# The last gate group of a two-layer trunk, cut into two halves of tokens instead of two halves of channels

**Trace summary.** One profiled execution on the slowest core, in us unless ns is written; L12 is line 12 of the kernel. 1 busy time (PEld: TensorE's weight loads), 2 busy tenths in 40 slices (PEclk: granted clock), 3 DMA queues, 4 the chain that ended last, 5 costly groups with the idle time before them and its releaser, 6 DMA issues.

```text
span 2324.9 us, 36441 instructions
## 1 busy us (share of the span) xinstructions
PE 2303.3 (99%) x12830; PEld 2016.2 (87%) x12830; DVE 1511.6 (65%) x1802; ACT 1225.7 (53%) x1524; POOL 82.0 (4%) x99
## 2 busy tenths in 40 slices
PE   8999999999999999999999999999999999999997
PEld 7899998888888888888888888888888888888887
DVE  8899876556556555678767666666456556555676
ACT  7875754445445435456666566554345345345454
POOL 0048000000000000000000000000000000000000
PEclk9999999999999999999999999999999999999999
DMA  8563765655655655655555555556656655655643
GB/s 256 183 188 122 226 183 193 209 175 189 208 181 181 210 187 181 200 188 174 181 179 168 172 168 171 182 181 207 191 181 199 195 184 193 194 185 195 190 152 120
DMA packets 366809, 431.40 MB, mean 186 GB/s; under 512 B 13312, under 2 KB 299136, under 8 KB 366720
## 3 DMA queue, kind: packets, MB, share of 16 engines
q1 hardware_dynamic: 366432, 429.97, 58.4%
q10 hardware_dynamic: 288, 0.23, 0.0%
HBM read 428.05 MB, written 2.10 MB: 185 GB/s over the span
## 4 chain that ended last, share of the span: by engine, by line
PE 87%; DVE 8%; ACT 2%; DMA 2%; issue 1%; SPq 0%; DVEq 0%; ACTq 0%
PE ps L513 32%; PE ps L710 30%; PE ps L519 16%; DVE Z L1870 3%; PE ps L511 2%; DVE spl L1404 2%; PE ps L518 1%; DMA raw<-in_w_in 1%; PE ps L556 1%; PE ps L557 1%; PE ps L558 1%; ACT spl L928 1%; PE O L691 0%; DVE pp L1682 0%; PE Z L665 0%
## 5 line engine op out<-in xcount | busy, mean ns | idle before, releaser
L1404 DVE TENSOR_TENSOR spl<-raw,spl 128x1024 fp32r<-128x1024 f32 x793 | 951.1, 1229 | 573.0 <-ACT spl L928 567.8
L928 ACT ACTIVATE spl<-raw 128x1024 fp32r<-128x1024 f32 (+1 forms) x801 | 822.2, 1055 | 681.9 <-PE ps L710 342.3
L513 PE MATMUL ps<-XA,spl 128*128 128x512 f32 x1792 | 455.8, 393 | 7.9 <-DVE spl L1642 7.0
L513 PE MATMUL ps<-XB,spl 128*128 128x512 f32 x1760 | 462.8, 393 | 0.0
L513 PEld LDWEIGHTS ps<-XA,spl 128*128 128x128 f32 x1792 | 318.9, 189 | 59.4 <-issue 7.8
L710 PE MATMUL ps<-spl,XA 128*128 128x512 f32 x1536 | 349.7, 389 | 0.0
L710 PE MATMUL ps<-spl,XB 128*128 128x512 f32 x1536 | 349.7, 389 | 0.0
L513 PEld LDWEIGHTS ps<-XB,spl 128*128 128x128 f32 x1760 | 305.8, 188 | 42.4
L710 PEld LDWEIGHTS ps<-spl,XA 128*128 128x128 f32 x1536 | 287.8, 188 | 59.5
L710 PEld LDWEIGHTS ps<-spl,XB 128*128 128x128 f32 x1536 | 287.8, 188 | 59.5
L519 PEld LDWEIGHTS ps<-XB,spl 128*128 128x128 f32 x1760 | 259.2, 190 | 31.1
(11 more groups left out here) (210 smaller groups left out, 1735.3 us busy)
## 6 DMA issues: line engine op xcount, KB each, us to landing
raw<-in_w_up SPq DMA_DIRECT2D x256, 512.0 KB, 4.1
raw<-in_w_down SPq DMA_DIRECT2D x256, 512.0 KB, 4.9
raw<-in_w_qkv SPq DMA_DIRECT2D x96, 512.0 KB, 4.5
raw<-in_w_gate SPq DMA_DIRECT2D x64, 512.0 KB, 4.5
raw<-in_w_in SPq DMA_DIRECT2D x63, 512.0 KB, 4.8
raw<-in_w_out SPq DMA_DIRECT2D x32, 512.0 KB, 4.5
raw<-in_w_o SPq DMA_DIRECT2D x32, 512.0 KB, 4.6
raw<-in_w_proj SPq DMA_DIRECT2D x8, 512.0 KB, 5.2
```

What stands on the lines that cost most here:

```text
L513: pe.matmul(ps[:, b + o, :], w[:, q, 0, c], x[:, kt, :, :], start=start, stop=False)
L928: return act.activation(out, in_, ACT.Copy, scale=scale)
L1404: dve.tensor_tensor(s[:, :, 1, :], raw[:, m % NRAW, :, :], s[:, :, 0, :].bitcast(F32), ALU.subtract).then_inc(lo_ready, 1)
```

**Old kernel.**

| what | us |
|---|---|
| profiled execution | 2326.66, span 2324.9, granted TensorE clock 0.998 |
| TensorE busy | 2303.3 (99%) |
| first half's products begin (L775) | 2299.59 |
| first half's sums leave PSUM (ScalarE L928) | 2305.54 |
| first half's squares done (ScalarE L1090) | 2308.71 |
| VectorE takes the second half's sums (L1610) | 2311.17 |
| scaling of `h` (VectorE L2081), four pieces | begins 2315.89, 4.61 busy |
| end of the last scaling | 2320.50 |
| two loads whose runs in memory are 512 bytes, 512 KB each (w_rg_a, w_rg_x) | 4.9 and 5.6 to landing |
| loads of w_in in the same stretch, runs of 1,024 bytes, 512 KB each | 5.0 to landing |

**Computes.**

```python
for i in range(DEPTH):            # 2
    ...
    gate = jax.nn.sigmoid(rms_norm(h, norm_ple_g[i]) @ w_ple_gate[i])   # 2048 x 2048
    h = h + (p[i] @ w_ple_proj[i]) * gate
return rms_norm(h, norm_f_g)
```

**Change tried.** The last group's first half is now tokens 0 to 127 of all 256 channels, and its second half tokens 128 to 255. In the first half a matmul has 256 columns (128 tokens, high and low) or 128; in the second all matmuls have 128 columns, 96 of them. The halves lie in different PSUM banks. The first half's statistics (`last_stats(0)`) and spread stand in TensorE's order between the second half's products, ahead of its third and its fourth chunk of weights. The scaling and the output go by halves of tokens: two of the three pieces of the first half right behind its spread, the third behind the second half's squares. Six output transfers take the place of four, with runs of 512 bytes in memory instead of 1,024.

```diff
 LAM_STEPS = 17
-OUT_PIECES = ((0, 2), (2, 6), (6, 11), (11, 16))
+OUT_PIECES = ((0, 4), (4, 10), (10, 16))
 SUMMED = tuple(k for k in range(C_GLU + 17, C_OUTB, 2) if (k - C_GLU - 17) % 8 < 6)
...
             mlp(1, C_MLP1)
             square(C_GATE1, w_gate[1])
-            for q, (t0, t1) in enumerate(OUT_PIECES):
-                sp.wait_ge(out_ready, q + 1)
-                sp.dma_start(outT[t0 * P:t1 * P, :].rearrange("(t p) n -> p t n", p=P),
-                             h[:, t0:t1, :]).then_inc(stored, 16)
-            sp.wait_ge(stored, 64)
+            for half, ready in enumerate((first_out, out_ready)):
+                c = slice(half * P, (half + 1) * P)
+                for q, (t0, t1) in enumerate(OUT_PIECES):
+                    sp.wait_ge(ready, q + 1)
+                    sp.dma_start(outT[t0 * P:t1 * P, c].rearrange("(t p) n -> p t n", p=P),
+                                 h[:, t0:t1, c]).then_inc(stored, 16)
+            sp.wait_ge(stored, 16 * 2 * len(OUT_PIECES))
         @block.gpsimd
...
                     for s in range(2):
                         whole(g + s, i * 2, m + 4 * s, i, x)
-            def by_halves(g, m, x):
-                b = 2 * (g % 2)
-                pe.wait_ge(sum_ready, g - 1)
+            def last_stats(half):
+                tok = slice(half * P, (half + 1) * P)
+                pe.wait_ge(sq_folded, 110)
+                pe.matmul(Z[:, half, 0:1], nacc[:, tok], onesD[:, 0:1], start=True, stop=False)
+                pe.wait_ge(half_sq, half + 1)
                 for o in range(2):
-                    c = slice(o * P, (o + 1) * P)
+                    mm = pe.matmul(Z[:, half, 0:1], tv[:, o, tok], onesD[:, 0:1], start=False, stop=(o == 1))
+                mm.then_inc(stat_ready, 1)
+            def spread(half):
+                pe.wait_ge(rstd_ready, 7 + half)
+                pe.matmul(O[:, half, 0:P], rC[:, half:half + 1].broadcast_to([P, P]), ident[:, :],
+                          start=True, stop=True).then_inc(rstd_spread, 1)
+            def by_tokens(g, m, x):
+                for half in range(2):
+                    b, tok = 2 * ((g + half) % 2), slice(half * P, (half + 1) * P)
+                    pe.wait_ge(sum_ready, g - 1 + half)
                     for j in range(4):
-                        lo_there(pe, m + j, 0)
-                        w = spl[:, (m + j) % NSPL, :, :, c]
-                        if o == 0:
-                            for q in range(4):
-                                pe.matmul(ps[:, b, :], w[:, q, 0, :], x[:, 4 * j + q, :, :],
-                                          start=(j == 0 and q == 0), stop=False)
-                            for q in range(4):
-                                mm = pe.matmul(ps[:, b, 0:256], w[:, q, 1, :], x[:, 4 * j + q, 0, :],
-                                               start=False, stop=(j == 3 and q == 3))
-                        else:
-                            for q in range(4):
-                                for n, (wh, xh) in enumerate(((0, 0), (0, 1), (1, 0))):
-                                    mm = pe.matmul(ps[:, b + 1, 0:256], w[:, q, wh, :], x[:, 4 * j + q, xh, :],
-                                                   start=(j == 0 and q == 0 and n == 0),
-                                                   stop=(j == 3 and q == 3 and n == 2))
+                        if half == 0:
+                            lo_there(pe, m + j, 0)
+                        elif j == 2:
+                            last_stats(0)
+                        elif j == 3:
+                            spread(0)
+                        for q in range(4):
+                            first, last = j == 0 and q == 0, j == 3 and q == 3
+                            for o in range(2):
+                                w, c, xt = spl[:, (m + j) % NSPL, q, :, :], slice(o * P, (o + 1) * P), x[:, 4 * j + q, :, tok]
+                                if half == 0:
+                                    pe.matmul(ps[:, b + o, 0:256], w[:, 0, c], xt, start=first, stop=False)
+                                    mm = pe.matmul(ps[:, b + o, P:256], w[:, 1, c], xt[:, 0, :], start=False, stop=last)
+                                else:
+                                    for n, (wh, xh) in enumerate(((0, 0), (0, 1), (1, 0))):
+                                        mm = pe.matmul(ps[:, b + o, 0:P], w[:, wh, c], xt[:, xh, :],
+                                                       start=(first and n == 0), stop=(last and n == 2))
                     mm.then_inc(half_done, 1)
-            def last_stats():
-                pe.wait_ge(sq_folded, 111)
-                for t in range(2):
-                    pe.matmul(Z[:, 0, t:t + 1], nacc[:, t * P:(t + 1) * P], onesD[:, 0:1],
-                              start=(t == 0), stop=False, skip_group_check=True)
-                pe.wait_ge(half_sq, 2)
-                for t in range(2):
-                    mm = pe.matmul(Z[:, 0, t:t + 1], tv[:, 1, t * P:(t + 1) * P], onesD[:, 0:1],
-                                   start=False, stop=(t == 1), skip_group_check=True)
-                mm.then_inc(stat_ready, 1)
-                pe.wait_ge(rstd_ready, 7)
-                for t in range(2):
-                    mm = pe.matmul(O[:, 0, t * P:(t + 1) * P], rC[:, t:t + 1].broadcast_to([P, P]), ident[:, :],
-                                   start=(t == 0), stop=True, skip_group_check=True)
-                mm.then_inc(rstd_spread, 1)
             def after_mlp(g, m, x, f_in, norm, last, halves=False):
...
                 if halves:
                     whole(g + 6, 0, m + 24, 0, x)
-                    by_halves(g + 7, m + 28, x)
+                    by_tokens(g + 7, m + 28, x)
             pe.wait_ge(consts_ready, 1)
...
             mlp(G_MLP1, C_MLP1, XB, XA, 32, 4, 32, H_MLP1)
             after_mlp(G_GATE1, C_GATE1, XB, 40, 5, (G_MLP1, H_MLP1), halves=True)
-            last_stats()
+            last_stats(1)
+            spread(1)
         @block.scalar
...
                 act.wait_ge(sum_ready, g)
-                for o in range(2):
-                    if o == 0:
+                for half in range(2):
+                    tok = slice(half * P, (half + 1) * P)
+                    if half == 0:
                         act.wait_ge(half_done, 1)
-                        copy(cross[:, 0, :], ps[:, 2 * (g % 2), 256:512]).then_inc(half_cross, 1)
-                    act.wait_ge(half_scaled, o + 1)
-                    act.activation(tv[:, o, :], tv[:, o, :], ACT.Sigmoid).then_inc(half_sig, 1)
-                    if o == 1:
-                        act.activation(lamc[:, 0:1], epsb[:, :], ACT.Sqrt)
-                        act.wait_ge(stat_ready, 7)
-                        act.activation(rC[:, :], Z[:, 0, 0:2], ACT.Sqrt, bias=epsb[:, :]).then_inc(root_ready, 1)
-                    act.wait_ge(half_h, o + 1)
-                    if o == 0:
-                        act.activation(tv[:, 0, :], h[:, 14, :], ACT.Square).then_inc(half_sq, 1)
-                    act.wait_ge(half_sq, o + 1)
-                    act.activation(h[:, 14 + o, :], h[:, 14 + o, :], ACT.Identity,
-                                   scale=gain(n, 14 + o)).then_inc(out_scaled, 1)
+                        b = 2 * (g % 2)
+                        copy(cross[:, :, tok], ps[:, b:b + 2, P:256]).then_inc(half_cross, 1)
+                    else:
+                        act.activation(lamc[:, 2:3], epsb[:, :], ACT.Sigmoid)
+                    act.wait_ge(half_scaled, half + 1)
+                    act.activation(tv[:, :, tok], tv[:, :, tok], ACT.Sigmoid).then_inc(half_sig, 1)
+                    act.activation(lamc[:, half:half + 1], epsb[:, :], ACT.Sqrt)
+                    act.wait_ge(half_sq, half + 1)
+                    for o in range(2):
+                        hh = h[:, 14 + o, tok]
+                        r = act.activation(hh, hh, ACT.Identity, scale=gain(n, 14 + o))
+                    r.then_inc(out_scaled, 1)
+                    act.wait_ge(stat_ready, 7 + half)
+                    act.activation(rC[:, half:half + 1], Z[:, half, 0:1], ACT.Sqrt, bias=epsb[:, :]).then_inc(root_ready, 1)
             act.dma_start(params[:, 0:CONV_A_W], par[:, 0:CONV_A_W]).then_inc(par_landed, 16)
...
             def last_gate(g, f):
-                for o in range(2):
-                    v, t, b = tv[:, o, :], 14 + o, 2 * (g % 2) + o
-                    if o == 0:
+                def finish(half, q):
+                    t0, t1 = OUT_PIECES[q]
+                    dve.wait_ge(out_scaled, 8 + half if t1 == NT else 7)
+                    hq = h[:, t0:t1, half * P:(half + 1) * P]
+                    dve.tensor_tensor(hq, hq, bcast(O[:, half, 0:P], t1 - t0), ALU.mult).then_inc(
+                        (first_out, out_ready)[half], 1)
+                for half in range(2):
+                    tok, b = slice(half * P, (half + 1) * P), 2 * ((g + half) % 2)
```

(40 more changed lines are left out.)

**Effect.** About level: a run takes 0.17% more time than it did.

The changed kernel takes 2331.42 us (median of 19 runs, 2330.23 to 2332.86) against 2327.30 us for the kernel before in runs beside it: 1.0017 of its time, 95% interval 1.0011 to 1.0023. It is 4.1 us slower.

The account below looks back on a forecast made before the run. TensorE was taken to bound the kernel to its last product, then a serial tail: products 6.5 us later, tail 3 us shorter, net about 3.6 us later, 2330.8 us, 8 times in 10 between 2328.8 and 2333.0.

Parts of the forecast that it names:

- The two effects: Last group: TensorE's products get longer, 17.9 us against 11.4, and the serial tail behind them shorter, 3 us saved.
- the forecast's own terms: Last group: products end 6.5 us later, tail saves 3 us; the forecast stated the net as about 3.6 us later.
- this length reaches the end: Last group: TensorE sets the time until its last product, at 2311.15 us; a serial tail of 13.75 us follows.
- the narrow matmul: Last group's products: a matmul of 128 columns takes about 0.10 us, against 0.12 for one of 256.
- The first half's statistics of the norm and their spread over the partitions: Among the products: about 0.75 us for three small float32 products and 0.55 us for one spread.
- no wait would stand beside the inserted statistics: Among the products: inputs there in time, squares 3.3 us after the first half, asked for after 4.8.
- The part behind the products: Gate, statistics, spread, scaling and output after the last product: falls from 13.75 to about 10.7 us, 3 us saved.
- The scaling of `h`: In the tail, behind the spread: shrinks from 4.61 to about 2.5 us.
- the last transfer: End of the tail: 384 KB instead of 640 KB, which took 3.8 us to land, with less queued ahead.
- The halved spread: In the tail, behind the last statistics: the spread is halved, 0.6 us saved.
- The feared loss: Output: 512-byte runs move markedly fewer bytes per microsecond; tail saves only about 1 us, time 2332.8 us; slower by over 0.2%: 0.34.

**Why the forecast held, and the term in it that was too small.**

The forecast was 2330.8 us, 3.6 us slower and just inside the 0.2% that count as no change: the last group's products would end 6.5 us later, and 3 us of that would be won back in the work behind them. Measured were 2331.42 us and a ratio of 1.0017 (0.17% slower, interval 0.11 to 0.23%): 4.1 us slower. The two effects were the right ones, and both reach the end. In the two profiled executions they measure 7.6 and 2.85 us, 4.75 us net, while the forecast's own terms, 6.5 less 3, give 3.5. That the measured 4.1 us comes nearer to 3.6 than 4.75 does is partly luck: the interval of the ratio stands for 2.6 to 5.4 us, so it holds them all, and the changed kernel's profiled execution reached the group 0.54 us earlier, for a reason that no run looked at.

**The main cause of the loss: the last group brings every weight into TensorE twice as often.** Cut by channels, each weight that was loaded served all 256 tokens and the group had 80 matmuls, in 11.39 us. Cut by tokens, it serves 128 tokens, and there are 160 matmuls, 18.10 us without the statistics. Halving the columns of a matmul (the activations that stream past a weight) does not halve its time: 0.120 us with 256 columns, 0.112 with 128, and 0.110 with 64 at the same granted clock. With the weights of the second half's 96 matmuls cut to 64 output channels, and their columns and count as they were, one took 0.0625 us (1.50 us for 24 where 128-wide weights took 2.74), and from the group's first matmul to the end the kernel was 4.4 us shorter. So a matmul of 128 columns or fewer is paced here by loading its own 128 by 128 weight, and one of 256 columns hardly costs more; only at 512 columns (0.93 us for four, 0.23 each) do the columns show. The Trainium skill, page "TensorE: Matmul & The Clock Gate", section "LDWEIGHTS (loading the stationary operand)", puts the time of a weight load, in ns, at its number of columns divided by 1.2: 107 ns for 128 and 53 ns for 64. The traces' time per matmul, 112 and 62.5 ns, lies 5% and 17% above these.

**That this length reaches the end was right.** When one matmul took the high and the low part of the activations together in the second half too (64 matmuls instead of 96), the products became 3.3 us shorter, a copy and an add behind them took 0.9 us back, and the kernel measured 2329.47 us instead of 2331.42. That is 1.0008 of the kernel before, with an interval of 0.9998 to 1.0018: the loss is mostly gone, and no gain is shown.

**The term that was mis-sized is the narrow matmul.** The forecast took "about 0.10" us for one of 128 columns, from a row of twelve matmuls elsewhere in the kernel of which half were wide, as what was left of the 1.31 us to the next line's start. It measured 0.112 in the second half and 0.115 in the mixed first half (7.35 us for 64). That made the first half 7.35 us instead of 7.0 and the second half's products 10.75 instead of 9.6: 1.5 us more. The first half's statistics of the norm and their spread over the partitions (small matmuls that now stand among the products) cost less than thought, 0.89 us instead of 1.3. Their sizes had been read where they stood alone between waits, and the spread's 1.24 us, moreover, at a granted clock of 0.50 (1.2 GHz); between the products, at 1.00, one spread took 0.27 us where 0.55 had been said. The spread before, by stretch (stretch, us, TensorE's busy us and count, granted clock, DMA share, GB/s):

```profile
2314.60:2315.90 1.30, 1.22 (x4) 0.50 0.02 6
```

In all the products grew by 7.6 us where 6.5 had been said. That no wait would stand beside the inserted statistics was right: the first half's squares, which the statistics add up, were done 3.3 us after its last product (at 2309.86), and the statistics began at 2311.77.

**The part behind the products was right in its sum and wrong in one piece.** It fell by 2.85 us (said: 3). The scaling of `h` gave 2.2 (4.61 to 2.41 us) and the last transfer 0.63 (4.40 to 3.77). The halved spread, for which 0.6 us had been said, gave nothing. It did shrink from 1.24 to 0.81 us, but the statistics ahead of it grew from 0.62 to 1.02 us: TensorE's granted clock, 1.00 when they ran before the change, was 0.50 after it. The moment of its fall differs between executions: in the one with the output held back, and TensorE's work the same, they took 0.79 us at a mean granted clock of 0.68. The statistics by stretch, before and after (columns as above):

```profile
2313.40:2314.10 0.70, 0.61 (x4) 1.00 0.00 0
```

```profile
2320.50:2321.00 0.50, 0.47 (x3) 0.50 0.00 0
2321.00:2321.60 0.60, 0.54 (x3) 0.50 0.00 0
```

**What the change buys is the early output.** With the first half's transfers held back until the first piece of the second half was scaled, and all else the same, the kernel took 2334.99 us: 3.6 us more. The part behind the products was then 14.4 us, longer than the 13.7 before the change, so the shorter scaling shortens the end only because half of the output has left by then. The feared loss, that the output's runs of 512 bytes in memory move fewer bytes per microsecond than runs of 1,024, is there and small. In the stretch of the output before and after the change (GB/s in 40 slices, 2316 to 2324.9 us and 2316 to 2329.1 us) the full slices of the last long stretch lie between 267 and 359, 341 on average, and between 249 and 311, 281 on average:

```profile
GB/s 0 0 0 0 0 0 32 331 354 345 115 5 313 345 354 345 350 267 345 355 359 331 359 350 267 341 354 359 336 345 354 359 331 345 359 327 92 0 0 0
```

```profile
GB/s 0 0 0 41 289 270 285 295 288 289 239 5 0 0 0 0 0 0 0 225 289 292 288 107 0 0 249 281 252 308 285 253 311 283 292 285 294 110 0 0
```

That is about a sixth less. For the 1.05 MB of the second half it makes some 0.6 us, an estimate from these two rates. With all six transfers queued without a gap the rate was the same (253 to 310), so the gaps between them are not its cause; that the length of the runs is, and not the smaller transfers, is not shown, since no run changed it alone. The Trainium skill, page "DMA: Bandwidth & Descriptors", section "Specifications", gives 512 bytes as the smallest transfer at line rate; against the 341 GB/s with runs of 1,024 bytes the trace, with 281, doesn't bear that out.

What stays open is the scatter of one or two microseconds between executions that comes from ahead of the last group; no run here looked at it.

**What to carry to other kernels.**

Before cutting a matmul's streaming side in two to overlap its tail, count the weights: where the trace shows the pace at one weight load per matmul (here 0.11 to 0.12 us from 64 to 256 columns), every extra pass over the weights costs its full time. Here only the step from 512 to 256 columns shortened a matmul much (0.23 to 0.12 us). Read the price of a narrow matmul from a run of equal ones, or take the wide one's as its price, rather than a remainder from a mixed run, and read a price at the granted clock at which it will be paid. If a split of the free axis is wanted for an early output, keep the weights' count down by joining operands that share a weight, and pay the extra add; here that took back 2 of the 4 us, and the split still won nothing.

**What the runs showed of the hardware that was not expected.**

With 96 matmuls of 64 columns on 128 by 128 weights, issued without a gap in the records (matmuls and weight loads busy for 16.00 of 16.00 us), TensorE's granted clock fell from 1.00 to 0.50 shortly before 2311 us, while they ran, and stayed there to the end of the products: 24 took 5.17 us where 24 of 128 columns took 2.74 at 1.00. The cut that left out half of the second half's columns made the kernel slower: 2339.99 us in its one run, and 37.87 us from the group's first matmul to the end of the span (2300.43 to 2338.3) where 128 columns took 30.05. A TensorE that looks busy in the records is thus no guarantee of the full clock; why it fell here is not shown. With 64-wide weights and 128 columns the clock stayed at 1.00 while the products ran.
